# Where VectorE adds three output blocks inside the first half of a feed-forward pair

**Profiler page.** The page is one execution under the profiler, slowest core; times in us unless marked ns, Lnnn a source line. Parts: engine busy times, 40 slices in busy tenths (PEclk is TensorE's granted clock), DMA queues, the critical chain, the costliest instruction groups (busy, mean ns, idle before and its releaser), DMA issues. The chain is left out here.

```text
span 3371.9 us, 51269 instructions
## 1 busy us (share of the span) xinstructions
PE 3014.2 (89%) x19508; PEld 2750.7 (82%) x19508; DVE 1543.6 (46%) x2318; ACT 1068.8 (32%) x1963; POOL 114.3 (3%) x133
## 2 busy tenths in 40 slices
PE   6999876886999999999998989587699999999997
PEld 5899853444989999999988988465499999999996
DVE  4243034564474444444564100785555444444546
ACT  4111112445453322333234111442444322333222
POOL 0000000000000000000000000451000000000000
PEclk9999977998999999999999999798799999999998
DMA  5342256872231111111123111232332111111113
GB/s 222 135 146 89 95 193 245 288 255 74 89 102 50 37 44 50 44 43 44 44 82 121 64 65 45 108 135 98 128 125 79 38 44 50 44 43 44 44 37 114
DMA packets 142142, 319.83 MB, mean 95 GB/s; under 512 B 12385, under 2 KB 75330, under 8 KB 133586
## 3 DMA queue, kind: packets, MB, share of 16 engines
q1 hardware_dynamic: 101330, 249.29, 21.3%
q10 hardware_dynamic: 40704, 69.09, 5.8%
HBM read 272.69 MB, written 45.64 MB: 94 GB/s over the span
## 5 line engine op out<-in xcount | busy, mean ns | idle before, releaser
L250 PE MATMUL f_acc<-h_hi,f_hi 128*128 128x352 f32 x1632 | 538.3, 330 | 11.8 <-issue 6.6
L250 PE MATMUL f_acc<-h_hi,f_lo 128*128 128x352 f32 x1632 | 532.4, 326 | 0.0
L250 PE MATMUL f_acc<-h_lo,f_hi 128*128 128x352 f32 x1632 | 529.5, 324 | 0.0
L250 PE MATMUL f_acc<-m_hi,f_hi 128*128 128x352 f32 x1248 | 412.5, 331 | 4.3 <-DVE m_lo L1556 3.3
L250 PE MATMUL f_acc<-m_hi,f_lo 128*128 128x352 f32 x1248 | 407.4, 326 | 0.0
L250 PE MATMUL f_acc<-m_lo,f_hi 128*128 128x352 f32 x1248 | 405.3, 325 | 0.0
L250 PE MATMUL f_acc<-f_ghi,f_hi 128*128 128x352 f32 x1056 | 345.6, 327 | 39.2 <-DVE y L1643 32.9
L250 PE MATMUL f_acc<-f_glo,f_hi 128*128 128x352 f32 x1056 | 340.9, 323 | 0.0
L250 PE MATMUL f_acc<-f_ghi,f_lo 128*128 128x352 f32 x1056 | 340.3, 322 | 0.0
L1643 DVE TENSOR_TENSOR y<-y,f_acc 128x1056 f32<-128x1056 f32 x160 | 198.7, 1252 | 297.9 <-PE f_acc L250 297.9
L250 PEld LDWEIGHTS f_acc<-h_hi,f_hi 128*128 128x128 f32 x1632 | 311.3, 191 | 14.8 <-issue 9.2
(11 more groups left out here) (362 smaller groups left out, 5052.6 us busy)
## 6 DMA issues: line engine op xcount, KB each, us to landing
f_st<-w_ffn SPq DMA_DIRECT2D x132, 512.0 KB, 3.5
kt<-cache_k SPq DMA_DIRECT2D x128, 256.0 KB, 5.1
att_vt<-cache_v SPq DMA_DIRECT2D x128, 256.0 KB, 5.7
gla_ada_w<-w_ada SPq DMA_DIRECT2D x16, 1024.0 KB, 5.7
x<-y ACTq DMA_DIRECT2D x9, 1408.0 KB, 5.5
ret_ada_w<-w_ada ACTq DMA_DIRECT2D x12, 1024.0 KB, 5.9
y<-w_qkv SPq DMA_DIRECT2D x10, 1024.0 KB, 6.1
open_ada_w<-w_ada SPq DMA_DIRECT2D x8, 1024.0 KB, 15.0
```

The lines of the kernel that those rows point to most:

```text
L250: last = nc.tensor.matmul(out, a(kk), b(kk), start=(n == 0), stop=(n == 3 * nk - 1))
```

**Timings so far.**

| what | value |
| --- | --- |
| median of three executions | 3374.9 us |
| the profiled execution, its own time | 3373.78 us |
| its span in the profile | 3371.9 us |
| mean granted TensorE clock over the span | 0.952 of full speed |
| TensorE matmuls busy | 3014.2 us, 89% of the span |
| TensorE weight loads busy (beside the matmuls) | 2750.7 us, 82% |
| VectorE busy | 1543.6 us, 46% |
| ScalarE busy | 1068.8 us, 32% |
| 128 x 1056 additions into `y` in the ten pairs, both layers | 160, mean 1252 ns |
| first convolution tap on VectorE | 88, mean 1333 ns |

**Computes.**

```python
def _conv_ffn(h, buf, w_up, conv_w, conv_b, w_down):
    L = h.shape[1]
    up = jnp.concatenate([buf.astype(h.dtype), h @ w_up], axis=1)
    y = conv_b
    for i in range(CONV_W):
        y = y + conv_w[i] * up[:, i:i + L]
    a, b = jnp.split(y, 2, axis=-1)
    return (jax.nn.gelu(a) * b) @ w_down, up[:, L:]
```

**Change tried.** The function that added both further taps of one convolution is split in two. In the first half of each pair VectorE's order becomes: near tap of the second convolution, block 2, far tap, block 3, the low part of the weight unit, block 4, and then the gate product. Before, it was: near tap, far tap, the low part of the weight unit, blocks 2 and 3, and the gate product, with block 4 behind it. The operations, their shapes and their number stay the same, and no semaphore target changes.

```diff
-            def taps(n, x):
+            def near_tap(n, x):
                 wv, _ = g.conv(l, n * 2 + x)
                 dve.wait_ge(affine, n * 2 + (x + 1))
                 nc.vector.scalar_tensor_tensor(out=cv[x][:, 2:], in0=up[x][:, 1:UC - 1], scalar=wv(1),
                                                in1=cv[x][:, 2:], op0=ALU.mult, op1=ALU.add).then_inc(tap, 1)
+
+            def far_tap(n, x):
+                wv, _ = g.conv(l, n * 2 + x)
                 dve.wait_ge(tap, n * 2 + (x + 1))
                 nc.vector.scalar_tensor_tensor(out=cv[x][:, 2:], in0=up[x][:, 0:UC - 2], scalar=wv(0),
                                                in1=cv[x][:, 2:], op0=ALU.mult, op1=ALU.add).then_inc(conv[x], 1)
+
+            def taps(n, x):
+                near_tap(n, x)
+                far_tap(n, x)
...
                 add(i, 0, u)
                 taps(i * 2, 0)
                 add(i, 1, u)
-                taps(i * 2, 1)
+                near_tap(i * 2, 1)
+                add(i, 2, u)
+                far_tap(i * 2, 1)
+                add(i, 3, u)
                 rest_unit(OUT + 2, i)
-                add(i, 2, u)
-                add(i, 3, u)
+                add(i, 4, u)
                 gate_hidden(i * 2)
-                for b in range(4, KB):
+                for b in range(5, KB):
                     add(i, b, u)
```

**Predicted.** The prediction took TensorE to bound the kernel in the feed-forward pairs; 20 waits x 1.9 = 38 us off 3374.9 gave 3337 us, between 3330 and 3348, with a chance of 0.94 for faster.

**After the run.** New time over old: 0.9876, so faster.

The kernel after the change took 3331.56 us (median of four executions, 3327.27 to 3337.51), the kernel before 3374.46 us (four executions as well, 3371.03 to 3378.8). The ratio is 0.9876 with a 95% interval of 0.986 to 0.9892, which is 42.9 us less, between 36.4 and 47.2 us. The profiled execution of after took 3327.27 us and spans 3325.5 us.

The account below looks back on a forecast made before the run.

Parts of the forecast that it names:

- TensorE bounds the pairs, and the wait is all that it loses there: Feed-forward pairs: TensorE busy 69.33 of 71 us at full clock, losing only one wait per pair for an addition into `y`.
- The wait is set by when VectorE starts block 2: Each pair: block 2 starts only at 1180.49 us, behind both taps and the weight's low part, losing 1.8 to 1.9 us.
- No new wait replaces the old one: Down blocks: block 2's addition ends some 0.7 us before TensorE wants the accumulator; block 3 also ends before block 5 needs it.
- The weight's low part may come 2.1 us later: VectorE's order: the low part comes 2.1 us later, but its unit is multiplied only some 8 us on, after the down blocks.
- The moves of blocks 3 and 4: Down blocks: block 3 ends at 1181.7, block 5 wanted about 1182.9; block 4 ends at 1184.2, block 6 wanted about 1185.7.
- The size: Both layers' pairs: 20 waits of 1.9 us give 38 us off; 33 us if only the matmul figure is recovered.
- The clock as a danger: Gapless stretches, about 1,400 us, granted 0.95 instead of 1.00 would take 74 us more, giving 3411 us; slower overall: chance 0.02.

**Why the prediction held, and where it was a few microseconds short.**

The main cause is shown. In the kernel before, TensorE stopped once in each of 20 feed-forward pairs because the fifth output block of the down-projection (block 4) needs the accumulator of block 2, and VectorE added block 2 only after both taps of a convolution and the low part of a weight unit. The waits were 38.7 us in sum, 1.93 us each. With the change no such wait is left in these pairs, and the stretches from first to last addition, 665.9 us in each layer before, last 646.6 us: 38.6 us less. The whole kernel became 42.9 us faster (36.4 to 47.2).

Point by point:

- **TensorE bounds the pairs, and the wait is all that it loses there.** Right. After the change it is busy 646.60 of 646.60 us in each layer.
- **The wait is set by when VectorE starts block 2.** Right, and tested in both directions. Taking the start of the near tap of the second convolution as zero, TensorE wants block 2 started at 1.93 us (its start before less the wait, 3.86 - 1.93; the other kernels test it). Before it started at 3.86 us, with a wait of 1.93. With the taps kept together and only the weight's low part moved behind, it started at 2.72 us, the wait was 0.80 us and the kernel took 3349.85 us. With the order of before and the gate product put ahead of block 2 too, it started at 5.05 us, the wait was 3.12 us and the kernel took 3413.53 us. Between the taps it starts at 1.24 us, and there is no wait. Each wait is the start minus 1.93 us within 0.02 us.
- **No new wait replaces the old one.** Right. Block 2 starts 1.93 - 1.24 = 0.69 us before TensorE would have to wait for it, as forecast. Block 3 is wanted one block of matmuls later, at 1.93 + 2.86 = 4.79 us (two additions that both wait for their sums start 2.87 us apart, 1178.08 and 1180.95). In the change it starts at 3.66 us. In the kernel that moves block 2 alone it starts at 4.79 us, and TensorE still doesn't stop.
- **The weight's low part may come 2.1 us later.** Right. It starts 4.82 us after the near tap instead of 2.73, and TensorE never waits for it. SyncE does, which the forecast left out: it issues the next weight transfer behind it, 6.20 us after the near tap instead of 4.11 (at 1177.88 us, before at 1180.74), and this costs nothing here.
- **The moves of blocks 3 and 4.** They were forecast to do no harm; the runs add that they do no good either. With block 2 alone moved the kernel took 3327.78 us (3325.66 to 3332.67), beside 3331.56 (3327.27 to 3337.51) of the full change. With block 4 alone ahead of the product it took 3371.71 us, beside 3375.29 of the kernel before, a ratio of 0.9995 (0.9981 to 1.0008).
- **The size.** Of the two prices in the trace, 38.7 us as the weight loads show the waits and 32.9 us as the matmuls do, the first was used in the sum, and it is the right one: the stretches became 38.6 us shorter. In the timeline of before the starts on both sides of a wait were 1.99 us apart and the two after it 0.26 us, where 0.16 is normal, which makes 1.83 + 0.10 = 1.93 us. The matmuls' idle time is smaller, since the last one is shown to end 0.32 us behind its start. The small slip was a normal distance of 0.165 us between matmuls, which had the waits inside it; 646.6 us over 4,016 matmuls give 0.161. It made no difference to the sum.
- **The clock as a danger.** It was feared that gapless stretches would be granted less. The granted clock was 1.00 before and after. What lowered it in these runs was the opposite, a longer wait.

The forecast of 3337 us is 5.4 us above the measured 3331.56. The difference of 42.9 us is 4.3 us more than the pairs give, though its interval, 36.4 to 47.2, holds their 38.6. In the two profiled executions it is 7.8 us more; 3.6 of these are the choice of executions, as the profiled one of after lies 4.3 us below its median and that of before 0.7. The 7.8 us lie outside the pairs' stretches. One part shows where, from the first matmul of the second layer's output projection to the first near tap behind it; its code is the same in both. By windows (from:to, length, TensorE busy with its matmuls, granted clock, DMA share, GB/s), before and after:

```profile
2398.40:2574.00 175.60, 158.72 (x839) 0.93 0.29 99
2376.90:2547.10 170.20, 153.42 (x840) 0.96 0.30 103
```

It is 5.4 us shorter in the second. TensorE's waits in it are the same to 0.1 us, and its matmuls are busy 5.3 us less at a higher granted clock. Over six profiled kernels of this study the time outside the pairs' stretches did not follow VectorE's order: 2040.1 us in the kernel before, 2039.0 with block 4 alone moved, 2038.0 with block 2 later, 2037.3 with block 2 alone moved, 2032.3 in the full change and 2031.9 with the taps kept together. Executions of one and the same kernel differ in this way too: the ten with block 4 alone moved go from 3367.99 us at a mean granted clock of 0.955 to 3383.06 us at 0.949, and thirteen of the kernel before lie up to 12.7 us apart. So most of the 7.8 us is probably a difference between executions.

What stays open is whether a few microseconds of it belong to the change. The medians of all five changed orders lie 2.6 to 9.2 us lower than their pairs alone account for, 3.4 us even where no wait changed (by itself within the noise), and with block 2 alone moved the interval of the gain, 40.5 to 54.0 us, doesn't reach down to the 38.3 us of its pairs. No run here tells why.

**What to carry to other kernels.**

When two accumulators alternate, the engine that drains them must start each drain early enough to end before the next product but one wants the buffer. Write down each drain's latest start in the draining engine's order, and move only the one that misses it: here one addition, moved ahead of two operations that had time to spare, was worth 38.3 of the 38.6 us, though the engine that adds was only 46% busy. Price such a wait by the distance of the instructions' starts on both sides of it, and work out the next drain's slack too: with that one addition moved, the drain behind it started exactly at its latest start, 4.79 us, and nothing more could have been put ahead of it for free.

**What the runs showed of the hardware.**

A wait can cost more than its length. Behind the 1.67 us that TensorE sat idle in each pair before the change, the granted clock stayed at 1.00, in every 2 us window of both stretches. With the gate product put ahead of block 2 too, the idle time was 2.85 us (2.63 in the last of the ten pairs of each layer), and the clock fell from 1.00 to 0.50, from 2.4 to 1.2 GHz, in 11 of 20 pairs after the matmuls had resumed; in the pair looked at, eleven distances between their starts were then 0.29 us instead of 0.16. The waits grew by 23.7 us in sum and the stretches from first to last addition by 40.8.

The Trainium skill's page "TensorE: Matmul & The Clock Gate" describes, in the section "HAM oscillation — how this bites in real kernels", a loop whose recurring waits for DMA, about 3 to 5 us each, let the clock fall in every round, so that the cost of the transition is paid again and again. The trace of the kernel with the later block 2 agrees in kind: the fall recurs along the loop, though only in 11 of 20 pairs, and with an idle TensorE of 2.85 us.
